# Moving the second-half copies of the gate and up weights from DVE to ACT in an expert loop

### Which function is being tuned?

```python
# t: 512 x 1024; 64 experts, each token goes to 8 of them; D_EXPERT = 256
hg = jnp.einsum('nd,edf->nef', tk, we_gate)
hu = jnp.einsum('nd,edf->nef', tk, we_up)
act = jax.nn.silu(hg) * hu * gk[..., None]       # gk: routing weight, 0 if not chosen
routed = jnp.einsum('nef,efd->nd', act, we_down)
shared = (silu(t @ ws_gate) * (t @ ws_up)) @ ws_down
out = layer_norm(ALPHA * x + g2 * (routed + shared))
```

### What was edited?

The two copies per half of `gu` part 1 (gate and up, each 128 x 1024 float32) are issued by ACT and no longer by DVE. They stand at the end of ACT's step, behind `result_out`, and for the first item behind `x_out`. DVE keeps part 0. What is copied, the buffers and what each copy waits for are the same. ACT's plan of register loads reaches one item further ahead.

```diff
+            def take_gu(item):                                  # ACT
+                wait(act, gu_half, item.n * 2)
+                for h in range(2):
+                    load = item.load(h)
+                    act.wait_ge(gu_in[1], load * 32 + 32)
+                    slot = slot_of(act, slot_reg, load)
+                    for b in range(2):
+                        last = nc.scalar.activation(gu_use[h][:, b, KD // 2:KD, :], gu[:, bass.ds(slot, 1), b, KD // 2:KD, :]
+                                                    .rearrange("p o k n -> p (o k) n"), ACT.Copy)
+                    last.then_inc(gu_second, 1)
...
-            plan = Plan(act, (ITEM_L,), -1, 1)
+            plan = Plan(act, (ITEM_L,), -1, 2)
             plan.start()
             x_out(Item(0, 0, plan))
+            act.wait_ge(sh_done, NT)
+            take_gu(Item(0, 0, plan))
...
                 if not first:
                     result_out(item.ahead(-1))
+                if not last:
+                    take_gu(item.ahead(1))
...
-            def take_gu(item, part):                            # DVE
-                wait(dve, gu_half, item.n * 2 - 1 + part)
+            def take_gu(item):
+                wait(dve, gu_half, item.n * 2 - 1)
                 for h in range(2):
                     load = item.load(h)
-                    dve.wait_ge(gu_in[part], load * 32 + 32)
+                    dve.wait_ge(gu_in[0], load * 32 + 32)
                     slot = slot_of(dve, slot_reg, load)
                     for b in range(2):
-                        ks = slice(part * KD // 2, (part + 1) * KD // 2)
-                        last = V.tensor_copy(gu_use[h][:, b, ks, :],
-                                             gu[:, bass.ds(slot, 1), b, ks, :].rearrange("p o k n -> p (o k) n"))
-                    last.then_inc(gu_second if part else gu_first, 1)
+                        last = V.tensor_copy(gu_use[h][:, b, 0:KD // 2, :],
+                                             gu[:, bass.ds(slot, 1), b, 0:KD // 2, :].rearrange("p o k n -> p (o k) n"))
+                    last.then_inc(gu_first, 1)
...
                 if not last:
-                    take_gu(item.ahead(1), 0)
+                    take_gu(item.ahead(1))
                 activate(item)
                 result_index(item)
                 if not end:
                     token_weight(item.ahead(2))
-                if not last:
-                    take_gu(item.ahead(1), 1)
```

More of the change, by code:

```diff
@@ L1878, in _ @@
             dve.wait_ge(sh_done, NT)
-            take_gu(Item(0, 0, plan), 0)
+            take_gu(Item(0, 0, plan))
             token_index(Item(0, 1, plan))
             token_weight(Item(0, 1, plan))
-            take_gu(Item(0, 0, plan), 1)
             pick_tokens(Item(0, 2, plan))
```

### What did one profiled run look like?

One profiled execution on the slowest core, in us unless ns is written; L12 is line 12 of the kernel. 1 busy time (PEld: TensorE's weight loads), 2 busy tenths in 40 slices (PEclk: granted clock), 3 DMA queues, 4 the chain that ended last, 5 costly groups with the idle time before them and its releaser, 6 DMA issues.

```text
span 1465.8 us, 22049 instructions
## 1 busy us (share of the span) xinstructions
PE 1321.2 (90%) x6117; PEld 728.0 (50%) x6117; DVE 879.6 (60%) x1836; ACT 601.9 (41%) x845; POOL 209.2 (14%) x379
## 2 busy tenths in 40 slices
PE   1899999999998899997999999897999999899592
PEld 0677778876666676444333333333333333333141
DVE  6545776677776442667665666454556565465067
ACT  0446352346665221221355555444455555355300
POOL 1000000001111000001222222212222222121012
PEclk9999999999999999998899999999999999899887
DMA  8612446621111444154786899999999999993392
GB/s 308 199 58 86 144 152 220 218 70 45 43 58 48 154 144 143 53 203 154 262 311 230 327 340 373 378 386 371 398 374 323 361 348 345 379 397 127 109 384 94
DMA packets 131009, 334.05 MB, mean 228 GB/s; under 512 B 16154, under 2 KB 55187, under 8 KB 129939
## 3 DMA queue, kind: packets, MB, share of 16 engines
q1 hardware_dynamic: 111762, 283.11, 53.2%
q0 software_dynamic: 19200, 50.36, 9.4%
HBM read 322.93 MB, written 31.46 MB: 242 GB/s over the span
## 4 chain that ended last, share of the span: by engine, by line
PE 33%; DMA 11%; DVE 3%; issue 2%; SPq 1%; ACT 1%; POOL 0%; ACTq 0%; DVEq 0%; POOLq 0%
PE bank L1030 19%; DMA gu<-in_we_up 10%; PE bank L1050 9%; PE bank L1018 3%; PE bank L1009 1%; PE bank L1038 1%; SPq L526 1%; DMA y_all<-y_rows 1%; PE bank L1083 1%; DMA down<-in_we_down 1%; DVE y_sum L1908 1%; ACT down_use L1294 1%; DVE y_sum L1912 0%; DVE x L1913 0%; DVE stats L1915 0%
## 5 line engine op out<-in xcount | busy, mean ns | idle before, releaser
L1030 PE MATMUL bank<-gu_use,x_t 128*64 128x512 f32 x1664 | 380.1, 611 | 0.0
L1854 DVE COPY gu_use<-gu 128x1024 f32 x416 | 270.2, 709 | 83.3 <-DMA gu<-in_we_up 44.3
L1030 PEld LDWEIGHTS bank<-gu_use,x_t 128*64 128x64 f32 x1664 | 117.6, 140 | 217.9 <-issue 217.0
L1050 PE MATMUL bank<-down_use,act_t 128*64 128x512 f32 x832 | 191.6, 603 | 4.8 <-ACT down_use L1294 4.8
L1294 ACT ACTIVATE down_use<-down 128x2048 f32 x104 | 193.2, 1912 | 0.0
L763 PE MATMUL bank<-h_hi,w_lo 128*128 128x512 f32 x448 | 185.4, 414 | 4.0 <-DVE w_lo L1423 3.9
L765 PE MATMUL bank<-h_hi,w_hi 128*128 128x512 f32 x448 | 176.0, 393 | 0.0
L764 PE MATMUL bank<-h_lo,w_hi 128*128 128x512 f32 x448 | 176.0, 393 | 0.0
L1423 DVE TENSOR_TENSOR w_lo<-stream,w_hi 128x1024 fp32r<-128x1024 f32 x72 | 87.8, 1222 | 115.5 <-ACT w_hi L1103 115.4
L664 POOL DMA_INDIRECT y_rows<-y_item,y_index x52 | 52.9, 1018 | 466.9 <-ACT y_item L1320 444.2
L1818 DVE TENSOR_TENSOR pick<-slot_id,places 128x512 fp32r<-128x512 f32 x53 | 36.7, 693 | 129.4 <-POOL columns L676 129.2
(11 more groups left out here) (280 smaller groups left out, 1597.5 us busy)
## 6 DMA issues: line engine op xcount, KB each, us to landing
gu<-in_we_gate SPq DMA_DIRECT2D x128, 512.0 KB
gu<-in_we_up SPq DMA_DIRECT2D x128, 512.0 KB
down<-in_we_down SPq DMA_DIRECT2D x64, 1024.0 KB
stream<-in_w_in SPq DMA_DIRECT2D x28, 1024.0 KB, 5.1
ada_w<-in_w_ada POOLq DMA_DIRECT2D x8, 2048.0 KB, 9.4
y_all<-y_rows SPq DMA_DIRECT2D x8, 2048.0 KB, 13.9
ada_first<-in_w_ada SPq DMA_DIRECT2D x8, 1024.0 KB, 16.0
stream<-in_p_rnn SPq DMA_DIRECT2D x4, 1024.0 KB, 5.8
```

The lines of the kernel that those rows point to most:

```text
L1030: last = nc.tensor.matmul(bank[item.par][rows, :], x_t[:, k, rows], gu_use[h][:, :, k, :], start=(k == 0), stop=(k == KD - 1))
L1050: last = nc.tensor.matmul(bank[5 + half][rows, :], act_t[:, f, rows], down_use[h][:, f, cols], start=(f == 0), stop=(f == FE - 1))
L1854: last = V.tensor_copy(gu_use[h][:, b, ks, :], gu[:, bass.ds(slot, 1), b, ks, :].rearrange("p o k n -> p (o k) n"))
```

### How fast was the old version?

| what | value |
|---|---|
| median of 3 runs | 1468.41 us (1463.32 to 1469.65) |
| the profiled execution's own time | 1467.59 us |
| its span | 1465.8 us |
| PE busy | 1321.2 us (90%) |
| DVE busy | 879.6 us (60%) |
| ACT busy | 601.9 us (41%) |
| POOL busy | 209.2 us (14%) |
| mean granted clock of TensorE | 0.964 |
| bytes moved by DMA | 334.05 MB |

### What was predicted before the run?

PE and DMA were taken to bound the expert loop in turn. 27 PE-paced items at 1.35 us gave 36 us, the other 25 added 5 us: 41 us, a little hidden, so 1506 us, between 1486 and 1530.

### Did it help?

Slower: a run takes 2.6% more time than it did.

The changed kernel took 1505.62 us (median of 4 runs, 1501.69 to 1506.87), the kernel before 1468.92 us (median of 4). The ratio is 1.026, with an interval of 1.0235 to 1.0285: 37 us slower, of which the profile must show where they went. The profiled execution took 1506.87 us, with a span of 1505.1 us.

A forecast was written before the change was run, and what follows sets the result against it.

The forecast's parts named there:

- The forecast time and direction: Whole kernel: 1506 us, between 1486 and 1530; slower by over 0.5% chance 0.91, within 0.5% 0.06, faster 0.03.
- the place in ACT's order, not ACT's total load: ACT's queue: part 1 copies stand behind the result copy, which waits for the projection; ACT's total stays below the period.
- The wait per item: PE before the second half of gate and up: needs part 1 at 1219.95, copies end near 1221.3, about 1.35 us.
- The number of items that pay it: Expert loop: 27 PE-paced items pay 1.35 us each, 36 us; DMA hides most in the other 25, adding 5 us.
- its sum of 41 us less a little: Expert loop: 36 us from 27 items plus 5 us from the other 25, a little hidden as DMA gets ahead.
- Nothing to gain on DVE: DVE: loses four copies per item, 2.50 us, which the PE-paced and DMA-bound stretches do not wait for; no gain.
- The late release of the ring: Weight prefetch: ring parts and down slots released some 6 us later, prefetch shallower; PE's slower pace roughly makes up for it.
- The strongest way to the other side: Whole loop: weight streams, not PE, set its length, PE's stalls only replace later DMA waits; 1472 us, within 0.5% chance 0.06.

### Why was the prediction right, and where its sum was not?

**The main cause.** The changed kernel is slower because TensorE waits in nearly every item for the second half of the gate and up weights. ACT can begin to copy them only behind the copy of the result, which itself waits for the projection's last matmul; TensorE meanwhile runs through the first half and needs the second before the copies are done. The step of the loop rose from 12.34 to 13.30 us. Three runs show it. They and their common base carry one more register operation per value of the plan; with it alone the changed kernel took 1506.40 us, with a step of 13.31 us, and the kernel before took 1464.72 us on that chip. With ACT's four copies moved ahead of the result copy, the step was 12.34 us and the time 1469.96 us. With the copies as late as in the changed kernel, but cut so that TensorE needs only two of them at the old moment and the other two 1.8 us later, its wait for them vanished and the time was 1482.76 us; most of what was left is a wait for the next copies in ACT's order, those of the down weights. With two small unused copies, 0.6 us together, put in front of the four, the step grew by 0.60 us and the time by 24.0 us.

**The forecast time and direction.** 1506 us was forecast, 1505.62 us measured. The mechanism was the one in the prediction: the place in ACT's order, not ACT's total load. ACT's busy share rose from 41 to 53%, and with the same copies ahead of the result copy that cost 5.2 us and not 42. That the number came out within 1 us is luck, as the next parts show: the wait was put too high and the items that pay it too few.

**The wait per item was put too high.** The forecast said that TensorE waits 1.35 us in every item; the step grew by 0.96. The forecast let the result copy and four copies of 1.05 us take 5.42 us from 1215.88 to 1221.3. In the trace after they take from 1204.10 to 1208.96, 4.86 us, because copies on ACT overlap: four take 3.89 us and not 4.2, they start 0.11 us before the result copy has ended, and the 0.14 us that the forecast had for issue did not appear. That is 0.56 us less. TensorE, on the other hand, was ready for the second part earlier than after half of 7.09 us: 32 matmuls in one run take 7.09 us and 16 alone 3.65, so the second 16 begin 7.09 - 3.65 = 3.44 us after the first and not 3.55. And it started 0.06 us after the copy had ended: 1.35 - 0.56 + 0.11 + 0.06 = 0.96.

The Trainium skill, ScalarE: Activation LUTs, section "What ACT_TABLE_LOAD costs", gives 186 ns plus 0.833 ns per element for an instruction of ACT with immediate scale and bias, with an overlap of about 93 ns between neighbours. An estimate from that page is 4 x 1039 - 3 x 93 = 3877 ns for four copies of 1024 elements. The trace agrees: 3.89 us for four, 1056 ns for one, so the overlap is 111 ns.

**The number of items that pay it was put too low.** The forecast took 27 items as paced by TensorE, some seven of them before 760 us (five have their silu before that), and let DMA hide most of the wait in the other 25, since they "already take 13 to 14 us". No item takes 14.1 us: that was a mean over steps. In the kernel before, 46 of the 51 steps from silu to silu are 12.34 us or less, and five are 14.7 to 21.4 us long. Counted over all 51 steps, 0.96 us more is 49.0 us. Back come 13.8 us, since what the long steps have over the median shrinks from 33.1 to 19.3 us. 49.0 - 13.8 = 35.2 us, and the loop grew by 35.3. That DMA gets ahead while the other steps are slower fits this, but no run isolates it.

What a long step is can be read from the kernel before, in the one of 21.08 us: DVE, then PE, then a stretch of nine us in the columns of the table by stretches (PE's granted clock and the DMA share stand before the last number).

```profile
948.47 1.30 DVE L1854 COPY gu_use<-gu 128x1024 f32 x2 [8.32 <-DMA gu<-in_we_up]
949.80 0.48 DVE L1862 SCALAR_TENSOR_TENSOR acted<-bank,picked,silu 128x256 f32<-128x256 f32 x1
950.42 0.68 PE L1038 MATMUL bank<-ident,acted 128*128 128x128 f32 x2 [5.53 <-DVE acted L1862]
951.99 9.37 PE L1030 MATMUL bank<-gu_use,x_t 128*64 128x512 f32 x32
953.00:962.00 9.00, 9.00 (x38) 3.07 (x35) 4.43 (x10) 2.62 (x3) 1.04 (x1) 0.80 1.00 359
```

DVE waits 8.32 us for weights, and the activation that TensorE needs stands behind that copy in DVE's order. TensorE waits 5.53 us, and its next 32 matmuls take 9.37 us and not 7.09 at a granted clock of 0.80: some 2.3 of the 8.7 us over the median are clock.

The two errors of the forecast, a wait too long and items too few, cancelled in its sum of 41 us less a little.

**Nothing to gain on DVE.** DVE's busy time fell from 879.6 to 748.5 us. The forecast saw no gain in that. With the copies on ACT at a place where TensorE doesn't wait for them, the kernel was not faster than before (ratio 1.0045, interval 1.0025 to 1.0064). Where TensorE did wait for DVE (19.8 us in five places before), DVE's copy stood waiting for DMA in the one read above, and with part of the copies on ACT ahead of the result copy TensorE still waited 22.0 us in six places for it.

**The late release of the ring.** The forecast said that ring parts come free some 6 us later and that TensorE's slower pace makes up for it; in the trace they come free 5.4 us later. SyncE did wait longer for them: at the program line where it waits most for a ring part (L403), 68.8 us in 13 waits for ACT's copies, against 30.3 us in 10 waits for DVE's before. With the copies ahead of the result copy it waited 30.9 us there, and with the late copies cut by k 72.4 us. Both of these kernels had 3.6 us more in their long steps than the kernel before, with an early release and with a late one, so a release 3.6 us later shows no cost of its own. These are single executions, whose loops also began up to 4.8 us apart. In the changed kernel the long steps are shorter than before, so late release adds nothing that could be seen.

**The strongest way to the other side,** that the streams of weights set the loop's length over all stretches and the waits only replace each other, holds for 13.8 of 49.0 us at most. The DMA share of 0.99 between 1000 and 1120 us says that DMA is busy. It doesn't say that each step waits for it.

**What stays open.** 4.0 us of the 39.3 us between the two spans lie outside the first and the last silu (1.7 ahead, 2.3 behind). The four kernels of the experiments reach their first silu between 704.9 and 710.0 us and the kernel before at 708.8, so a part of that may be no effect of the change; it wasn't followed further. Why the long steps shrink when the others grow is argued and not isolated.

### What carries over to other kernels?

When work goes to a less busy engine, follow its in-order queue: ask what the instruction ahead of the work waits for, add the durations from there, and compare with the moment at which the consumer needs the first piece. A 53% busy engine can cost 2.6% if the place is wrong, and the same work one call earlier, ahead of the result copy, cost 0.45%. Before the items of a loop are sorted by what bounds them, list the single steps: a mean of 14.1 us was made of steps of 12.3 us and a few of 17 to 21 us, and the first kind pays for every wait that is added. And when one late piece is mended, look at the next in the same queue: behind the gate and up copies stood the down copies, late by 0.27 us.

### What did the runs show of the hardware?

Copies on ACT that follow each other overlap: one of 128 x 1024 float32 has 1056 ns in the profile, four in a row 3.89 us, so a further one costs (3.89 - 1.056) / 3 = 0.94 us. Two of 128 x 256, 0.42 us each, delayed what came behind them by 0.61 us. A sum of single durations overstates such a chain, here by 0.3 us of 4.2.

A group of matmuls that was split by a wait of 0.75 us in the profile lengthened the step by 0.96 us. The modelled ends of pipelined matmuls cover the rest: two groups of 16 are shown with 3.65 us each, one run of 32 with 7.09 us, 0.21 us less. With a shown wait of 1.36 us the step was 0.60 us longer again. Here the difference of the shown waits was right, and each of them was about 0.2 us too small.

After TensorE had waited 5.53 us, its granted clock was 0.80 over the next 9 us, so between its levels of 1.2 and 2.4 GHz in the mean, and 32 matmuls took 9.37 us. The waits of 0.75 us in each item left it at 1.00 over 120 us.
